# GLA values, masked scores and turned keys as f16 pairs; GpSimd's tile work on VectorE

## What was changed

`v_tok`, `aT` and `k_tok` become f16 pairs. Each f32 product with them becomes three f16 products; the product with the state S stays f32. ScalarE writes the high halves and VectorE the low ones; the masked scores go by way of `qk_d`, which holds the decayed queries and keys before. The norm factor of the GLA heads (`gnorm`) is multiplied into the rows of the output weights once at the start, so its multiply on every tile is gone. The rest of GpSimd's work in the tiles is issued by VectorE. Cut to its core:

```diff
-        v_tok = sb("v_tok", [P, GH * DV])
+        v_raw = sb("v_raw", [P, GH * DV])
+        v_tok = v_raw[:, :].bitcast(F16).rearrange("p (s k) -> p s k", s=2)
-        k_tok = sb("k_tok", [P, 2, P])
-        aT = sb("aT", [P, 2, 2, P])
+        k_tok = sb("k_tok", [P, 2, 2, P], F16)
+        aT = sb("aT", [P, 2, 2, 2, P], F16)
-        gnorm = sb("gnorm", [P, DV])
+        gnorm = sb("gnorm", [P, 2])
...
 TensorE
-                            last = pe.matmul(o_ps[:, o], aT[:, b, q, :], v_tok[:, o], start=False, stop=(q == 1))
+                            for n, (i, j) in enumerate(((0, 0), (0, 1), (1, 0))):
+                                last = pe.matmul(o_ps[:, o], aT[:, i, q, b, :], v_tok[:, j, o], start=False,
+                                                 stop=(q == 1 and n == 2))
...
-                    for hd in range(GH):
-                        b, q = hd // 2, hd % 2
-                        last = pe.matmul(u_ps[DK * q:DK * (q + 1), b, :], k_tok[0:n, b, DK * q:DK * (q + 1)],
-                                         v_tok[0:n, hd * DV:(hd + 1) * DV], start=True, stop=True)
+                    for b in range(2):
+                        for m, (i, j) in enumerate(((0, 0), (0, 1), (1, 0))):
+                            for q in range(2):
+                                hd = 2 * b + q
+                                last = pe.matmul(u_ps[DK * q:DK * (q + 1), b, :], k_tok[0:n, i, b, DK * q:DK * (q + 1)],
+                                                 v_tok[0:n, j, hd * DV:(hd + 1) * DV], start=(m == 0), stop=(m == 2))
...
 ScalarE
-                        act.activation(wo[:, WO_HI[i], :], out_rows[i], ACT.Copy, scale=WSCALE).then_inc(w_half, 1)
+                        act.activation(wo[:, WO_HI[i], :], out_rows[i], ACT.Copy,
+                                       scale=gnorm[:, 1:2] if i < GH else WSCALE).then_inc(w_half, 1)
...
-                    act.activation(v_tok[:, :], bank7[:, :], ACT.Copy, scale=DESCALE).then_inc(sem["v_ev"], 1)
+                    act.activation(v_tok[:, 0, :], bank7[:, :], ACT.Copy, scale=DESCALE).then_inc(sem["v_hi"], 1)
...
                     act.activation(pair_tok[:, 0, :], late[:, 0:D], ACT.Copy).then_inc(sem["p_hi"], 1)
+                    act.wait_ge(sem["a_masked"], t + 1)
+                    act.activation(aT[0:64, 0, :, :, :], qk_d[0:64, :, :, :], ACT.Copy)
+                    act.activation(aT[64:128, 0, :, :, 64:128], qk_d[64:128, :, :, 64:128], ACT.Copy)
+                    act.activation(k_tok[:, 0, :, :], kt_ps, ACT.Copy).then_inc(sem["at_hi"], 1)
...
 VectorE (functions rope and v_keys hold GpSimd's instructions of before)
+                if c.prev2:
+                    dve.wait_ge(sem["y_mul"], t - 1)
+                    dve.wait_ge(sem["res_copied"], 16 * (t - 1))
+                    dve.tensor_tensor(y_buf[par], y_buf[par], x_res[:, :], ALU.add).then_inc(sem["y_final"], 1)
...
+                if c.cur:
+                    rope(t, c.half, par)
                 if c.prev:
                     dve.wait_ge(sem["pv_mm"], t)
...
                 if c.cur:
+                    v_keys(c)
...
+                    dve.wait_ge(sem["v_hi"], t + 1)
+                    dve.scalar_tensor_tensor(v_tok[:, 1, :], bank7[:, :], DESCALE, v_tok[:, 0, :],
+                                             ALU.mult, ALU.subtract).then_inc(sem["v_ev"], 1)
...
+                    dve.tensor_tensor(k_off[:, :, :], k_d[:, :, 0:CHUNK],
+                                      fac[:, :, 4:5].to_broadcast([P, 2, CHUNK]), ALU.mult)
+                    dve.tensor_tensor(halves(q_int), halves(q_d),
+                                      fac[:, :, 0:2].unsqueeze(3).to_broadcast([P, 2, 2, CHUNK]), ALU.mult)
+                    dve.tensor_tensor(halves(k_out), halves(k_d),
+                                      fac[:, :, 2:4].unsqueeze(3).to_broadcast([P, 2, 2, CHUNK]), ALU.mult)\
+                       .then_inc(sem["gla_sc"], 1)
...
-                        dve.tensor_tensor(aT[0:64, :, q, :], a_ps[q][0:64, :, :],
+                        dve.tensor_tensor(qk_d[0:64, q, :, :], a_ps[q][0:64, :, :],
                                           causal[0:64, :].unsqueeze(1).to_broadcast([64, 2, P]), ALU.mult)
...
-                    dve.tensor_copy(k_tok[:, :, :], kt_ps).then_inc(sem["at_d"], 1)
+                    last.then_inc(sem["a_masked"], 1)
...
                     dve.reciprocal(etmp[:, :], etmp[:, :]).then_inc(sem["sg_r"], 1)
+                    dve.wait_ge(sem["at_hi"], t + 1)
+                    dve.tensor_tensor(aT[0:64, 1, :, :, :], qk_d[0:64, :, :, :], aT[0:64, 0, :, :, :], ALU.subtract)
+                    dve.tensor_tensor(aT[64:128, 1, :, :, 64:128], qk_d[64:128, :, :, 64:128],
+                                      aT[64:128, 0, :, :, 64:128], ALU.subtract)
+                    dve.tensor_tensor(k_tok[:, 1, :, :], kt_ps, k_tok[:, 0, :, :], ALU.subtract).then_inc(sem["at_d"], 1)
...
+                    dve.wait_ge(sem["sg_x"], t + 1)
+                    dve.wait_ge(sem["rden"], t + 1)
+                    sg = gates[:, 512:1024].rearrange("p (b k) -> p b k", b=GROUPS)
+                    dve.tensor_tensor(sg, sg, rden[:, :].unsqueeze(2).to_broadcast([P, GROUPS, HD]), ALU.mult)\
+                       .then_inc(sem["sg_g"], 1)
...
 GpSimd (everything of `program` is gone; of the tiles only the norm of the last input stays)
-            all_tiles(pool, program, 2)
+            norm_x(NT, 0)
```

More of the change, by code:

```diff
@@ L160, in hybrid_layer @@
         bsum = sb("bsum", [P, 2, P])
-        q_d = sb("q_d", [P, 2, P])
-        k_d = sb("k_d", [P, 2, P])
+        qk_d = sb("qk_d", [P, 2, 2, P])
+        q_d, k_d = qk_d[:, 0, :, :], qk_d[:, 1, :, :]
         q_int, k_out = lsp, la
@@ L183, in hybrid_layer @@
         bias_rows = gates[:, 512:1024].rearrange("p (w k) -> p w k", w=2)
-        g_pre_rows = v_tok[:, 0:UNIT]
+        g_pre_rows = v_raw[:, 0:UNIT]
         gate_bias_rows = stage[:, 256:256 + UNIT]
@@ L243, in hybrid_layer @@
                      "ident_z ident mask_z causal scan_z scan_m state_in gaT_one ga_lo w_al_hi w_al_lo mod_mm "
-                     "mod_out h_dma h_turn zeroed kcache_t cache_kA gdiag_d gate_bc gate_row x_sq x_lnd x_rs xs h_f32 "
+                     "mod_out h_dma h_turn zeroed gn_scaled kcache_t cache_kA gdiag_d gate_bc gate_row x_sq x_lnd x_rs xs h_f32 "
                      "h_hi h_lo res_copied y_final out_stored kv_stored qk_mm ksg_mm pv_mm sq_mm gat_mm "
@@ L247, in hybrid_layer @@
                      "gat_ev p_hi p_lo probs_dma mix_hi mix_lo mix_dma v_ev pair_hi pair_lo pair_dma ka_prev k_ev "
-                     "cache_hi cache_lo vc_hi vc_lo mix_turn probs_turn pair_turn v_turn "
+                     "cache_hi cache_lo vc_hi vc_lo mix_turn probs_turn pair_turn "
                      "ident16 rope_m rope vb_lo v_keys z_abs z_e z_l la_d scan bc_d fac_d fac_e e_pos e_neg qk_d "
-                     "gla_sc at_d s_upd o_sq o_lnd o_rs mix_gla mix_swa smax m_pos m_neg sink_d p_exp den rden "
-                     "gg_e gg_1 gg_r gg_x gg_g sg_e sg_1 sg_r sg_x sg_g y_sq y_lnd y_rs y_mul").split():
+                     "gla_sc at_hi at_d a_masked v_hi s_upd o_sq o_lnd o_rs mix_gla mix_swa smax m_pos m_neg sink_d p_exp den rden "
+                     "gg_e gg_1 gg_r gg_x sg_e sg_1 sg_r sg_x sg_g y_sq y_lnd y_rs y_mul").split():
             sem[name] = ctx.enter_context(nc.semaphore(name))
@@ L671, in _ @@
                 load_const(g_post_rows[n:P:32, :], g_post[0].rearrange("(j k) -> j k", j=4), "bias_load")
-            load_const(gnorm[:, :], gla_norm_g[0].partition_broadcast(P), "const_load")
+            load_const(gnorm[:, 0:1], gla_norm_g[0].rearrange("(v o) -> v o", o=1), "const_load")
             for i in range(2):
@@ L708, in split_hi @@
                         if i == 0:
+                            act.wait_ge(sem["gn_scaled"], 1)
                             act.wait_ge(sem["mod_mm"], 3)
@@ L844, in program @@
                         act.wait_ge(sem["a_mm"], t)
-                    act.activation(k_d[:, :, :], q_d[:, :, :], ACT.Exp, scale=-1.0 / TAU).then_inc(sem["e_neg"], 1)
+                    act.activation(k_d, q_d, ACT.Exp, scale=-1.0 / TAU).then_inc(sem["e_neg"], 1)
                     act.wait_ge(sem["e_neg"], t + 1)
-                    act.activation(q_d[:, :, :], q_d[:, :, :], ACT.Exp, scale=1.0 / TAU).then_inc(sem["e_pos"], 1)
+                    act.activation(q_d, q_d, ACT.Exp, scale=1.0 / TAU).then_inc(sem["e_pos"], 1)
                     act.wait_ge(sem["fac_d"], t + 1)
@@ L895, in _ @@
             dve.memset(gaT[2 * LOWRANK:GA_ROWS, :], 1.0).then_inc(sem["gaT_one"], 1)
-            dve.memset(aT[64:128, :, :, 0:64], 0.0)
+            dve.memset(aT[64:128, :, :, :, 0:64], 0.0)
             dve.wait_ge(sem["c_exp"], 1)
@@ L924, in split_lo @@
                     if kind == "out":
+                        if i == 0:
+                            dve.wait_ge(sem["gn_scaled"], 1)
```

(75 more changed lines are left out.)

## What the kernel has to compute

```python
h = rmsnorm(x, g_pre) * (1.0 + scale) + shift
gq, gk, gv, gg, ga, sq, sk, sv, sg = split(h @ w_in)
log_a = log_sigmoid(ga @ w_alpha + b_alpha) / 16
# GLA, blocked: q_in = q*exp(b), k_in = k*exp(-b), k_out = k*exp(b_end - b), b = cumsum(log_a)
inter = q_in @ S
A     = (q_in @ k_in^T) * causal
intra = A @ v
S_new = exp(b_end) * S + k_out^T @ v
o_gla = rmsnorm(inter + intra, gla_norm_g) * silu(gg)       # gla_norm_g: one factor per value channel
# the other half: rotary on q and k, sliding-window attention with sinks, over two chunks of 64
o_swa = softmax_with_sinks(q k^T) @ v * silu(sg)
o = concat(o_gla, o_swa) @ w_out
y = x + gate * rmsnorm(o, g_post)
```

## Where the time went without the edit

| | before |
|---|---|
| time, median of 3 runs | 1589.28 us (1588.24 to 1589.5) |
| the profiled execution's own time | 1589.67 us |
| its span | 1587.9 us |
| TensorE matmul busy | 1530.1 us, 96% |
| VectorE busy | 1018.9 us, 64% |
| ScalarE busy | 594.4 us, 37% |
| GpSimd busy | 359.1 us, 23% |
| chain that ended last, TensorE's share | 94% |
| mean granted TensorE clock | 0.985 |

### One profiled run, no edit

One profiled execution on the slowest core, in us unless ns is written; L12 is line 12 of the kernel. 1 busy time (PEld: TensorE's weight loads), 2 busy tenths in 40 slices (PEclk: granted clock), 3 DMA queues, 4 the chain that ended last, 5 costly groups with the idle time before them and its releaser, 6 DMA issues.

```text
span 1587.9 us, 30636 instructions
## 1 busy us (share of the span) xinstructions
PE 1530.1 (96%) x11968; PEld 898.0 (57%) x11968; DVE 1018.9 (64%) x1746; ACT 594.4 (37%) x1814; POOL 359.1 (23%) x478
## 2 busy tenths in 40 slices
PE   5779999999999999999999999999999999999994
PEld 3456556566565565566555565665655655666552
DVE  1868666667677666666666666676776666666662
ACT  2635433343333333433334333333333334333331
POOL 1111222222122222222221222221222222222220
PEclk9889999999999999999999999999999999999997
DMA  9972433323333333323333333233233333243222
GB/s 317 309 188 64 84 84 90 89 65 78 89 75 64 76 89 89 82 64 85 76 63 81 85 89 89 63 79 89 67 73 76 89 89 80 65 87 71 41 59 56
DMA packets 306795, 144.97 MB, mean 91 GB/s; under 512 B 268177, under 2 KB 293226, under 8 KB 306762
## 3 DMA queue, kind: packets, MB, share of 16 engines
q1 hardware_dynamic: 306176, 144.31, 37.6%
q10 hardware_dynamic: 586, 0.21, 0.1%
HBM read 63.14 MB, written 17.56 MB: 51 GB/s over the span
## 4 chain that ended last, share of the span: by engine, by line
PE 94%; DMA 2%; DVE 1%; SPq 1%; issue 1%; ACT 0%; POOL 0%; DVEq 0%; ACTq 0%
PE bank L433 59%; PE pairP L433 22%; PE pairQ L606 2%; PE pairQ L530 2%; PE pairQ L562 2%; PE pairQ L534 2%; PE pairQ L570 1%; DMA late<-pair_tok 1%; PE bank L446 1%; DMA w_hi<-in_w_ada 1%; PE bank L583 1%; PE bank L616 1%; PE bank L612 0%; PE bank L617 0%; PE pairP L446 0%
## 5 line engine op out<-in xcount | busy, mean ns | idle before, releaser
L433 PE MATMUL bank<-w_hi,hT 128*128 128x512 f16 (+1 forms) x2640 | 739.1, 360 | 5.3 <-DVE w_lo L932 5.3
L433 PE MATMUL bank<-w_lo,hT 128*128 128x512 f16 (+1 forms) x1320 | 475.1, 360 | 0.0
L433 PEld LDWEIGHTS bank<-w_hi,hT 128*128 128x128 f16 x2640 | 258.5, 98 | 263.4 <-issue 14.3
L433 PE MATMUL pairP<-wo,late 128*128 128x512 f16 x1584 | 349.8, 381 | 1.1 <-ACT stage L741 1.1
L433 PEld LDWEIGHTS pairP<-wo,late 128*128 128x128 f16 x1584 | 151.8, 98 | 186.6 <-issue 2.9
L433 PEld LDWEIGHTS bank<-w_lo,hT 128*128 128x128 f16 x1320 | 129.3, 98 | 118.9 <-issue 1.1
L433 PE MATMUL bank<-hT,w_hi 128*128 128x128 f16 x2112 | 183.2, 221 | 4.5 <-DVE hT L946 4.5
L433 PE MATMUL bank<-hT,w_lo 128*128 128x128 f16 x1056 | 181.2, 221 | 0.0
L433 PEld LDWEIGHTS bank<-hT,w_hi 128*128 128x128 f16 x2112 | 165.4, 99 | 12.6 <-DVE hT L946 4.9
L1021 DVE SCALAR_TENSOR_TENSOR gates<-pairQ,o_r,gates 128x128 f32<-128x128 f32 x132 | 37.2, 344 | 146.1 <-ACT o_r L687 146.1
L1276 POOL TENSOR_TENSOR gates<-gates,rden 128x512 f32<-128x512 f32 x33 | 51.9, 1573 | 334.5 <-DVE rden L1177 334.5
(11 more groups left out here) (196 smaller groups left out, 2068.5 us busy)
## 6 DMA issues: line engine op xcount, KB each, us to landing
x_in<-in_x_prompt SPq DMA_DIRECT2D x32, 512.0 KB, 3.5
x_res<-in_x_prompt SPq DMA_DIRECT2D x32, 512.0 KB, 3.8
out<-stage SPq DMA_DIRECT2D x32, 512.0 KB, 2.9
wo<-in_w_in SPq DMA_DIRECT2D x8, 1024.0 KB, 11.3
w_hi<-in_w_ada SPq DMA_DIRECT2D x4, 1024.0 KB, 9.2
w_lo<-in_w_ada SPq DMA_DIRECT2D x4, 1024.0 KB, 12.7
wo<-in_w_ada SPq DMA_DIRECT2D x4, 1024.0 KB, 8.0
late<-pair_tok SPq DMA_TRANSPOSE x165, 3.2
```

Of the source, the lines that this page charges most:

```text
L433: last = pe.matmul(out, a(c, i), b(c, j), start=(c == 0 and n == 0), stop=(c == KC - 1 and n == 2))
```

## On the chip

The kernel needs nearly the same time, 0.46% less.

The kernel after the change takes 1581.41 us (median of 6 runs, 1580.53 to 1583.14), beside 1589.16 us before (6 runs on the same chip): a ratio of 0.9954, 95% interval 0.9941 to 0.9967.

A forecast was written before the change was run, and what follows sets the result against it. TensorE, busy 96% of the span, was taken to bound the kernel; 0.20 us (masked scores) and about 0.1 us (state update) less per tile, likely 0.2 to 0.3 us over 33 tiles, 7 to 10 us, gave 1580.5 us, range 1576 to 1586.

The forecast's parts named there:

- TensorE bounds the kernel and the time follows its work per pass: Whole kernel: TensorE is busy 96% of the span, so time follows its work per tile unless a moved piece makes it wait.
- Masked scores: Masked-score products of four heads on TensorE: 0.88 us in f32, 0.68 us as three f16 products, 0.20 us less per tile.
- State update: State update's four f32 matmuls, 0.59 us: twelve f16 products take 0.1 us less if overlapped, otherwise about 0.1 us more.
- Sum: Masked-score and state-update savings on TensorE together: 0.2 to 0.3 us per tile, times 33 tiles, 7 to 10 us.
- No new wait: Low halves on VectorE end near 824.2 us, TensorE's output projection near 826.2, so no new steady wait.
- the rotary on VectorE: Rotary work moved to VectorE: delays the head and mix transposes by 1 to 2 us against slack of 4 us.
- The rival: VectorE, waiting for ScalarE's high halves, releases each next tile 1 us or more late: about 1610 us; slower given 0.07.
- VectorE, some 200 us more, near 78% busy: VectorE's added tile work: some 6 us per tile, about 200 us in all, ending near 78% busy.

## Review

### Why the prediction was right

I forecast 1580.5 us (1576 to 1586), faster; measured were 1581.41 us against 1589.16 us. The main cause is the one forecast: TensorE's own matmul time in the masked-score and state-update products, 0.296 us less in each steady pass. One step failed: that no new wait would come, which does not hold in the first two passes.

**TensorE bounds the kernel and the time follows its work per pass: right.** It is busy 96% before and after, and no wait of TensorE appears in the steady passes. Steady passes went from 45.01 to 44.72 us. With the f16 pairs alone, and GpSimd's work left where it was, the pass took the same 44.72 us and the kernel 1579.51 us against 1587.72 us. With the move to VectorE alone it was 45.01 us and 1588.58 us against the same 1587.72 us. So the pairs make the gain, and the move makes none.

**Masked scores, 0.20 us less per pass: right for the products, 0.16 us for the stage.** The products of two heads went from 0.44 or 0.45 us in f32 to 0.34 us as six f16 products, 0.21 us per pass. The unchanged f32 product with the state between them got 0.05 us longer, which I had not counted. An f32 matmul of this shape takes 0.22 us, in two records of the trace, and an f16 product of the same shape 0.056 us, so three of these are 0.17 us. The Trainium skill, in "Perfetto Trace Analysis", section "Engine Utilization", halves TensorE's output rate for the mode FP32_LOW_HIGH. By that rate one such f32 product would be 0.11 us, an estimate from that page's factor and the 0.056 us here, and the switch to three products would have cost time. The f32 products here took twice that, and the measurement decides.

**State update, 0.1 us less if the two column halves overlap: right, and shown.** The stage went from 0.59 to 0.46 us. With all four heads written to one half of the partitions, the same twelve products took 0.79 us and the pass 45.05 us (one run): without the overlap the pairs would have made this stage slower, and the pass would have kept nothing of the gain. The Trainium skill says in "TensorEngine Tiling (Array Packing)", section "Key Properties", that different tiles can execute weight loads and matmuls in parallel; the two runs agree, 0.47 against 0.79 us. I had taken the overlap from the f32 rows and assumed that the order with the two heads taking turns carries it. The order is not what carries it: with the three products of each head in a row the stage took 0.47 us as well; why is open.

**Sum, 0.2 to 0.3 us per pass, 7 to 10 us over 33 passes: right, and partly by luck in how close it came.** 0.296 us per pass gives 8.3 us over 28 steady passes. The start lost 2.6 us in the profiled run and the end gained 1.8 us: 7.5 us. The forecast of 1580.5 us stands for 0.27 us per pass; the pass gained more than that, and a loss in the start-up that was not forecast took it off again. 0.6 us of the gain at the end are TensorE's clock and not the change: the same 48 products of the last output projection took 12.72 us before and 12.13 us after, at a mean granted clock of 0.82 and 0.87.

**No new wait: right in the steady passes, wrong in the start-up.** I placed the end of the low halves, which release TensorE's next pass, at 824.2 us in the trace of before, 2 us ahead of TensorE; in the trace after they end at 822.1 us and TensorE's next pass starts at 824.47, a slack of 2.3 us. As TensorE waits in no steady pass, the rotary on VectorE, which I had delay the transposes by 1 to 2 us within a slack of 4 us, held TensorE up in no steady pass; these two figures I did not measure. But the first tile has no output projection ahead of the next pass, in the second VectorE also has splits of the output weights to do, and there TensorE waited 2.65 and 1.24 us for the halves. The same waits came with the pairs alone and GpSimd's work left on GpSimd (3.5 us in total), and went when the halves were written ahead of the exponentials and the reciprocal in these two tiles (1578.95 us, third stage with the state at 200.68 us). The step that failed is that I read the slack in one steady pass and took it for all 33. How much of the 3.9 us reaches the end is open: the next wait, for the gate rows, took between 6.6 and 9.2 us in the runs with pairs.

**The rival, a wait of 1 us or more in each pass, about 1610 us: did not come.** No such wait is in the steady passes. By its own terms (33 us of waits less 8 us) it stands at about 1614 us, not 1610.

**VectorE, some 200 us more, near 78% busy: too much, by 56 us.** It is 144 us more, and 74% busy (200 us more would have been 77%). VectorE's instructions were not taken to change when GpSimd falls idle, and some got shorter: scaling the next input took 1541 ns with GpSimd at work and 1282 ns without, adding the shift 1621 and 1225 ns. With the pairs alone, and GpSimd at work, they took 1542 and 1621 ns. These two make 20 of the 56 us; the rest was not followed up. The Trainium skill's "GPSIMD Engine Reference", section "Specifications", lists GpSimd's SBUF interfaces as shared with VectorE, with contention for instructions that read two inputs from SBUF; these two rows agree. It moved no time, as VectorE does not bound the kernel: with the move alone the kernel took 1588.58 us against 1587.72 us.

### What to carry to other kernels

On a kernel that TensorE bounds, time each f32 matmul from one start to the next in the trace and compare it with three f16 products of the same shape; here 0.22 against 0.17 us, and the gain of the whole change was that difference and its like in the state update. Look also at which partitions products with 64 weight columns write: here twelve of them cost 0.47 us over both halves and 0.79 us in one, and this decides whether the switch to three products pays. A slack read in a steady pass says nothing of the first passes, where another engine's queue may come last. A difference of 1 to 3 us between two single traces can come from the start-up or from TensorE's clock in the last tile; compare a gain per pass over the steady passes first.

### What the runs showed of the hardware

- f16 products with 64 weight columns, spread over both column halves, took 0.46 to 0.47 us for twelve, in turns or head by head; all in one half, 0.79 us. I had expected the order to matter by 0.17 us.
- An f32 product of 128 x 256 took 0.43 us behind f32 products (the second product with the state, before) and 0.48 us behind f16 ones (the same product after); the first one, which stands behind f16 products in both kernels, took 0.49 us in both. Why is not known.
- TensorE's clock in the last tile differs from run to run: behind a wait of about 8 us the last output projection, 48 unchanged products, took 10.53 us at a mean granted clock of 1.00, 12.13 us at 0.87 and 12.72 us at 0.82 (the pairs alone, the change, before).
- The start-up varies by itself: the third GLA output stage began at 203.79 us in the kernel after and at 201.42 us in the run that differs from it only in the order of the state update, with TensorE's wait for the gate rows 8.9 against 6.6 us.
